# Low parts of the token-layout prefix tiles: from GpSimd to the end of VectorE's step

**Profiler page.** One profiled execution on the slowest core, in us unless ns is written; L12 is line 12 of the kernel. 1 busy time (PEld: TensorE's weight loads), 2 busy tenths in 40 slices (PEclk: granted clock), 3 DMA queues, 4 the chain that ended last, 5 costly groups with the idle time before them and its releaser, 6 DMA issues.

```text
span 456.7 us, 6102 instructions; the slowest of 8 cores (446.9 to 456.7 us)
## 1 busy us (share of the span) xinstructions
PE 407.8 (89%) x2131; PEld 337.2 (74%) x2131; DVE 301.5 (66%) x594; ACT 266.0 (58%) x524; POOL 44.4 (10%) x31
## 2 busy tenths in 40 slices
PE   2978989974978869879998999999999999999994
PEld 1766877864867767767786888888888889888883
DVE  2557856577797997896796867464746575654414
ACT  3677468866677767565455496646454565533303
POOL 0005000042232332242000000000000000000000
PEclk9999999998898998898999999999999999999997
DMA  7697571058244542510482448655556565586102
GB/s 215 195 280 243 170 259 46 1 186 276 81 150 146 176 141 93 184 47 2 126 298 76 141 119 269 217 185 182 185 174 195 156 248 152 168 283 192 47 0 92
DMA packets 22030, 73.04 MB, mean 160 GB/s; under 512 B 3216, under 2 KB 3440, under 8 KB 22000
## 3 DMA queue, kind: packets, MB, share of 16 engines
q1 hardware_dynamic: 22000, 72.66, 48.7%
HBM read 71.60 MB, written 1.05 MB: 159 GB/s over the span
## 4 chain that ended last, share of the span: by engine, by line
PE 65%; DVE 19%; DMA 6%; ACT 4%; issue 3%; SPq 2%; DVEq 0%; ACTq 0%
PE bank L1661 9%; PE bank L1660 9%; PE bank L1659 9%; PE bank L1716 5%; PE bank L1718 4%; PE bank L1717 4%; DMA raw<-w_in 3%; DVE stat L879 3%; PE bank L1453 2%; DVE kd_hi L960 2%; DVE wl L868 2%; PE bank L1454 2%; PE bank L1455 2%; DVE p_lo L893 2%; DMA raw_t<-own_tok 2%
## 5 line engine op out<-in xcount | busy, mean ns | idle before, releaser
L868 DVE SCALAR_TENSOR_TENSOR wl<-raw,gains,wh 128x512 fp32r<-128x512 f32 (+2 forms) x144 | 99.8, 750 | 34.5 <-ACT wh L506 34.4
L506 ACT ACTIVATE wh<-raw,gains 128x512 fp32r<-128x512 f32 (+2 forms) x144 | 92.8, 715 | 17.4 <-DMA raw<-w_in 10.7
L1661 PE MATMUL bank<-wl,ht_hi 128*128 128x512 f32 (+1 forms) x192 | 72.8, 379 | 0.0
L1659 PE MATMUL bank<-wh,ht_hi 128*128 128x512 f32 (+1 forms) x192 | 72.3, 377 | 0.0
L1660 PE MATMUL bank<-wh,ht_lo 128*128 128x512 f32 (+1 forms) x192 | 72.1, 375 | 0.0
L447 POOL TENSOR_TENSOR x_lo<-raw_t,x_hi 128x1024 fp32r<-128x1024 f32 x15 | 37.3, 2485 | 130.8 <-ACT x_hi L553 130.8
L1325 PE MATMUL bank<-wh,x_hi 128*128 128x512 f32 (+1 forms) x72 | 29.3, 407 | 14.2 <-DVE wl L868 14.2
L1660 PEld LDWEIGHTS bank<-wh,ht_lo 128*128 128x128 f32 x192 | 36.1, 188 | 7.6
L1659 PEld LDWEIGHTS bank<-wh,ht_hi 128*128 128x128 f32 x192 | 36.1, 188 | 7.0
L1661 PEld LDWEIGHTS bank<-wl,ht_hi 128*128 128x128 f32 x192 | 36.0, 188 | 6.9
L866 DVE TENSOR_TENSOR wl<-raw,wh 128x1024 fp32r<-128x1024 f32 x22 | 26.6, 1223 | 21.7 <-ACT wh L504 21.4
(11 more groups left out here) (220 smaller groups left out, 796.6 us busy)
## 6 DMA issues: line engine op xcount, KB each, us to landing
raw<-w_gu SPq DMA_DIRECT2D x44, 512.0 KB, 4.7
raw<-w_down SPq DMA_DIRECT2D x22, 512.0 KB, 4.3
raw<-w_in SPq DMA_DIRECT2D x19, 512.0 KB, 6.5
raw_f<-pre_feat SPq DMA_DIRECT2D x16, 512.0 KB, 3.8
raw_t<-pre_tok SPq DMA_DIRECT2D x16, 512.0 KB, 4.9
raw<-w_out SPq DMA_DIRECT2D x8, 512.0 KB, 4.1
raw<-w_kz SPq DMA_DIRECT2D x4, 272.0 KB, 3.7
raw_f<-own_feat SPq DMA_DIRECT2D x4, 256.0 KB, 7.5
```

The lines of the kernel that those rows point to most:

```text
L506: e = act.activation(hi[:, o:o + w], raw[n % RAW_SLOTS][:, o:o + w], ACT.Copy, scale=g)
L868: e = dve.scalar_tensor_tensor(out=lo[:, c], in0=raw[n % RAW_SLOTS][:, c], scalar=g, in1=hi[:, c].bitcast(F32), op0=ALU.mult, op1=ALU.subt ...
L1659: pe.matmul(bank[:, 0:w], hi, w_hi, start=k == 0, stop=False)
L1661: e = pe.matmul(bank[:, 0:w], hi, w_lo, start=False, stop=k == KT - 1)
```

**Timings so far.**

| what | us |
|---|---|
| median of 3 runs (457.47 to 459.56) | 457.72 |
| span of the profiled execution, slowest core (core 3) | 456.7 |
| spans of the eight cores in that execution | 446.9 to 456.7 |
| VectorE busy, share of the span | 301.5 (66%) |
| TensorE busy, share of the span | 407.8 (89%) |
| GpSimd busy | 44.4 (10%) |

**Reference program.**

```python
G = jnp.cumsum(log_a.reshape(B, nc, CHUNK, GLA_HEADS, GLA_DK), axis=2)
G_tot = G[:, :, -1]
k_dec = kc * jnp.exp(G_tot[:, :, None] - G)
dS = jnp.einsum('bnthk,bnthv->nbhkv', k_dec, vc)
def step(S, inp):
    a_c, dS_c = inp
    S = a_c[..., None] * S + dS_c
    return S, S
_, S_all = lax.scan(step, S0, (a_chunk, dS))
```

**Change tried.** The loop over `PRE` token tiles leaves GpSimd's list. The same subtraction, on the same buffers and with the same wait and signal, becomes a function `tok_lo(j)` on VectorE, which is called once in each step of the prefix loop, behind the step's other work and ahead of the weight unit where the step has one. GpSimd has no work left in the loop.

```diff
@@ gpsimd
-        for j in range(PRE):
-            pool.wait_ge(t_hi_ok, j + 1)
-            pool.tensor_tensor(t_lo[j % 3][:, :], raw_t[tok_slot(j + TILES + 1)][:, :], t_hi[j % 3][:, :].bitcast(F32),
-                               ALU.subtract).then_inc(t_lo_ok, 1)
@@ vector
+        def tok_lo(j):
+            dve.wait_ge(t_hi_ok, j + 1)
+            dve.tensor_tensor(t_lo[j % 3][:, :], raw_t[tok_slot(j + TILES + 1)][:, :], t_hi[j % 3][:, :].bitcast(F32),
+                              ALU.subtract).then_inc(t_lo_ok, 1)
@@ vector, prefix loop
             if j in extra:
                 extra[j]()
+            tok_lo(j)
             if j in SPLIT_STEPS:
                 split()
```

**Predicted.** In the prefix loop TensorE waits for VectorE, which GpSimd's subtractions hold up. Gains of 17.5 (ten middle steps), 3.9 (first steps) and 0.6 (tail) make 22.0 us: 457.7 to 436 us, own range 430 to 441, stated 429 to 446.

**Outcome.** New time over old: 0.963, so faster.

| | before | after |
|---|---|---|
| median, us | 457.72 (3 runs beside those of after) | 441.65 (4 runs) |
| ratio after / before, 95% interval | | 0.963 [0.960, 0.966] |
| span of the profiled execution, slowest core (core 3 both times) | 456.7 | 439.6 |
| spans of the eight cores | 446.9 to 456.7 | 431.4 to 439.6 |

The kernel became faster by 3.7%, which is 16.1 us between the medians and 16.8 by the ratio. A fourth run of before took 492.62 us in a slower state that some executions of any of these kernels fall into, and such runs are left out of every time here. The forecast was 436 us, 22 less than before, with a range of 429 to 446: the sign and the range hold, the gain was forecast 5 to 6 us too large.

The account below looks back on a forecast made before the run.

Parts of the forecast that it names:

- GpSimd holds VectorE up: Prefix loop: each GpSimd subtraction lengthens one VectorE instruction on SBUF tiles, by 1.78 us in the mean.
- The plain step: Prefix-loop step without extra work: VectorE goes from 7.14 to 6.04 us; TensorE's own work is 6.38.
- Ten middle steps: Prefix loop, end of `p_lo` at 121.99 to `z_s` at 206.44: from 84.5 to 67 us, gaining 17.5 (16.1 to 19.0).
- First steps: Start of the prefix loop: three VectorE stretches go, new instructions come in; 3.9 us gained in sum.
- I cost it at nothing: SyncE's token loads wait for VectorE's later signal: 6 to 7 us of lead against 5.0 median landing, no cost.
- The clock: TensorE in the prefix loop: upper level in ten steps, loss kept in first and last; gain 4.5 smaller at 0.91.
- The rest of the span: Behind the ten steps: `k_n` at 212.45 loses its 1.76 us stretch behind the last new instruction; 0.6 gained.
- one for one: Rival: TensorE's waits stay, only VectorE's time is exchanged, 9.8 to 16.5 us; put at 446 us, chance 0.12.
- Loads too late: Rival: token tiles land after 8 us, squares wait in each middle step, 15 us given back; 451 us, chance 0.05.
- Slower: Rival: GpSimd does not cause the stretch, so 17 us are added to VectorE; 475 us, chance 0.03.
- no change: Rival: another wait of the same length stands behind the one removed, such as ScalarE's `k_n`; 457.7 us, chance 0.03.
- What would show it: Prefix-loop signs: plain VectorE durations, gate products 6.4 to 7.3 us apart, `z_t` wait below 0.8, clock above 0.95.

Follow-up runs that it names:

- first and unit together: Changed kernel with step 1's low part ahead of Newton and SyncE's loop weight loads behind even token tiles: 438.62 us, ratio 0.956.
- the first two experiments: Changed kernel plus two spare GpSimd subtractions per token tile: 468.84 us; changed kernel without any token-tile subtraction, TensorE rereading the high part: 434.10 us.

**Why the prediction was right or wrong, point by point.**

**GpSimd holds VectorE up.** Right, and shown in both directions: the long instructions are gone with GpSimd's runs, and a spare run brings them back at 1.8 us each. The forecast's mean stretch of 1.78 agrees with that by chance: it is the mean of six rows, five of them from the first steps and the tail, and nowhere are the rows longer by the "about that" of GpSimd's 2.4 to 2.5 us. All fifteen of core 3 make 1.94, the ten of the middle steps 2.07. The Trainium skill ("SBUF — State Buffer", Who interferes with whom) has the shared pair held for the whole instruction, from which the forecast estimated a price of up to 2.4 us for each run; the kernel without low parts shows 1.57 each.

**The plain step.** Forecast 6.04 on VectorE, measured 6.05. TensorE's own step of 6.38 is 6.24 to 6.33 in the plain steps of after on core 3, and 6.26 without low parts.

**Ten middle steps.** Forecast 67 us, between 65.5 and 68.4; measured 68.5 on core 3 and 68.0 in the mean. With the weight unit elsewhere in the queue it is 66.9, so the 67 fits VectorE and TensorE, and the 1.0 above it is the loads. That it fits so closely is in part luck: the forecast took the middle between two bounds, 65.5 and 68.4, and did not derive it. The gain of 17.5 was mis-sized all the same, by its base: the 84.5 us of before are those of core 3, the core with the lowest clock in these steps (0.94), while the other seven have 81.3 to 82.9 at 0.96 to 0.98 and the mean is 82.3. The mean gain is 14.3; of the 3.2 missing, 2.2 are the base and 1.0 the loads.

**First steps.** Forecast 3.9, measured 1.9 on core 3 and 2.9 in the mean. The stretches did go, but the squares of step 2 then waited for their tile. With that wait mostly gone the stage is 24.6, a gain of 4.8.

**SyncE, "I cost it at nothing".** This is the step that failed. The forecast gave the loads one step of lead and compared 6 to 7 us with a median landing of 5.0. It did not follow the signal of the second tile, which comes after two new instructions in a crowded step, and it did not ask what stands ahead of a token load in SyncE's queue: a weight unit that waits for VectorE. Both showed up in shorter steps, where less slack is left: 5.9 us of waits on core 3, of which about 3 reach the end (first and unit together, against after; the intervals just touch, the stages show 1.9 and 0.9).

**The clock.** The loss was forecast kept in the first and last steps, gone in the ten: 0.88 in the first and 1.00 in the ten, as said; the last steps came out at 1.00 too, where 0.79 had been granted before in the corresponding 7.6 us. The rest of the span gained 0.8 on core 3 and 0.5 in the mean, against 0.6.

**The sum and the range.** The forecast's own range was 430 to 441, and 441.65 lies just above it. That upper end, 441.6 by the working (457.7 - 16.1), was meant for an unchanged clock, which did not come. The stated 429 to 446 holds because half of one for one had been added, a rival that falls: that part is luck. Against the 22.0 forecast stand 17.7 in the mean of the cores: 2.2 are missing for the base, 1.0 for loads in the ten steps, 1.0 in the first steps. On the slowest core the place of the loop's start comes in as well, which moves by up to 8 us between cores and put core 3 back by 1.6.

**The rivals.** Loads too late came true in part: three waits, not ten, and 3 us, not 15. One for one falls although its 446 us lies nearer to 441.65 than the forecast's 436, and although the largest exchange that it allowed gives 441: its reason was that TensorE's waits stay, and they went from 15.5 to 4.8 us. Slower and no change fall with the first two experiments.

**What would show it.** Plain durations and the clock above 0.95 hold. The distance of gate products was to be 6.4 to 7.3 and is 6.2 to 7.5 in the ten middle steps; the wait for `z_t` was to be below 0.8 and is above it in three places on core 3, up to 1.04 behind a step with a weight unit (175.70). By the letter that one wait, and the squares that wait, are signs of the two rivals; by their sums they are small parts of what those rivals needed.

What stays open: how much of the gain in the ten steps is the clock's own, since it rose with the shorter waits and no run holds it fixed; why core 3 of before, with waits for `z_t` like the others' (15.4 to 15.7 us), was granted less; and what sets the start of the loop apart from core to core.

**What to carry to other kernels.**

GpSimd work that reads SBUF beside a VectorE near the critical path is to be counted as VectorE's time, by the lengthening of the VectorE rows that lie inside its runs; and here it could not be taken back by halves, since the runs that were left met other instructions, TensorE waited longer behind them and its granted clock fell. When a signal that frees a buffer moves to another engine, follow it into the load queue, with whatever else stands in that queue ahead of the load. Take the base of a stage from all cores, with the clock granted in it, not from the slowest one alone.

**What the runs showed of the hardware that was not expected.**

Fewer GpSimd runs can each cost more: seven of them left 12.6 us of waits for `z_t`, fifteen had 15.5, though each run lengthened VectorE's rows by as much, 1.95 and 1.94 us in the mean; and with the longer single waits (up to 3.1 us, before at most 2.12) the clock in the ten middle steps was 0.93 to 0.94. GpSimd fills of the same length (2.2 us a tile) made casts longer, by up to 0.45 us each, and no subtraction. Among the cores of one execution of the kernel before, the clock granted in the same ten steps ranged from 0.94 to 0.98, and the stage's length followed it, from 84.5 to 81.3 us.
